# Earlier requests for merge weights and shifted copies, glu units by quarters, another load order and spare matmuls in a decoder layer kernel

### What does this kernel compute?

```python
h = rms_norm(x, norm_pre_w)
q, k, v, z_a, u_glu, z_c, ga, gc = split(h @ w_in)          # 2048 -> 11264 columns
o = diff_attention(rotary(q), rotary(k), v, lam)            # 8 heads, two softmax maps each
o = rms_norm(o, subln_w) * (1 - lam_init) * silu(z_a)
y_attn = o @ w_o_attn
u = u_glu + b_glu
u = u[..., :1024] * sigmoid(u[..., 1024:])
u = causal_depthwise_conv(u, w_dw, b_dw)                    # width 31
u = silu(layer_norm(u)) * silu(z_c)
y_conv = u @ w_pw2 + b_pw2
m = sigmoid(ga) * y_attn + sigmoid(gc) * y_conv
x = x + rms_norm(m @ w_out, norm_post_w)
```

### What does the change do?

- The first four gate panels (`f_load`) and the first merge weights (`wop_load`) are requested at the start of, or within, the last attention group, not behind it. Even cores request only the first merge weights there.
- `shift_load` of blocks 1 to 7 goes through ScalarE's queue on odd cores; that of block 0, and all on even cores, stays on SyncE's.
- `glu_mm` can take its two chains alternately by quarters of the features, calls a function in the middle (`mid`), and takes its PSUM banks from an argument.
- `own_sums` is split from `own_roots`, and halves, squares and sums of the second and third input groups are reordered; the order of the first nine glu units changes.
- The third input group is requested behind the second weight panel, ahead of the third.
- `spare` runs matmuls whose results nobody reads, at four places among the first units.

```diff
@@ -608,6 +608,8 @@
 
     def own_sums(g):
         sum_cols([So[:, c:c + 128] for c in tiles_of(g)], [('So', g)])
+
+    def own_roots(g):
         rsqrt(rgrp[:, g, :], bank(6, 3), 3, 1024.0 / D, 1e-6, [('ps', 6)], [('rgrp', g)])
         for i in range(3):
             t.op('dve', lambda e, i=i: e.tensor_scalar(out=dg[i], in0=ident, scalar1=rgrp[:, g, i:i + 1], scalar2=1024.0, op0=ALU.mult, op1=ALU.mult),
@@ -644,31 +646,42 @@
                  reads=[('ps', b)], writes=[('Rx', g)])
 
 
-    gpar = {}
-
-    def glu_mm(cc, g):
+    gbase = {}
+    gcnt = [0, 0]
+
+    def glu_mm(cc, g, base=None, quart=False, mid=None, spare=None):
+
         w, rw = panel(P_GLU + cc)
         c, n = H.xg[g]
-        par = len(gpar) % 2
-        gpar[cc, g] = par
-        for x in (1, 0):
-            for dc in range(16):
+        if base is None:
+            base = 2 * (gcnt[0] % 2)
+            gcnt[0] += 1
+        gbase[cc, g] = base
+        step = 4 if quart else 16
+        for k, (d0, x) in enumerate((d0, x) for d0 in range(0, 16, step) for x in (1, 0)):
+            for dc in range(d0, d0 + step):
                 t.op('pe', lambda e, dc=dc, x=x: e.matmul(
-                    bank(2 * par + x, n), lhsT=w[:, dc, 128 * x:128 * x + 128], rhs=hTo[:, dc, c:c + n],
-                    start=(dc == 0), stop=(dc == 15)), reads=[rw[dc // 4], ('hTo', g, dc // 4)], writes=[('ps', 2 * par + x)], sig=(dc == 15))
+                    bank(base + x, n), lhsT=w[:, dc, 128 * x:128 * x + 128], rhs=hTo[:, dc, c:c + n],
+                    start=(dc == 0), stop=(dc == 15)), reads=[rw[dc // 4], ('hTo', g, dc // 4)], writes=[('ps', base + x)], sig=(dc == 15))
+            if mid and k == (3 if quart else 0):
+                mid()
+            if spare and k in (1, 3, 5):
+                spare()
 
     def glu_ev(cc, g):
-        par = gpar[cc, g]
+        par = gcnt[1] % 2
+        gcnt[1] += 1
+        base = gbase[cc, g]
         c, n = H.xg[g]
         Rg = R1[:, c:c + n]
         tgv, tav = tg_b[par][:, 0:n], ta[par][:, 0:n]
         u0 = c + 32 - HALO
-        t.op('dve', lambda e: e.tensor_tensor(out=tgv, in0=bank(2 * par + 1, n), in1=Rg, op=ALU.mult),
-             reads=[('ps', 2 * par + 1), ('R1', g)], writes=[('tg', par)])
+        t.op('dve', lambda e: e.tensor_tensor(out=tgv, in0=bank(base + 1, n), in1=Rg, op=ALU.mult),
+             reads=[('ps', base + 1), ('R1', g)], writes=[('tg', par)])
         t.op('act', lambda e: e.activation(out=tgv, in_=tgv, func=AF.Sigmoid, bias=bglu[:, 8 + cc:9 + cc]),
              reads=[('tg', par), 'cf'], writes=[('tg', par)])
-        t.op('dve', lambda e: e.tensor_tensor(out=tav, in0=bank(2 * par, n), in1=Rg, op=ALU.mult),
-             reads=[('ps', 2 * par), ('R1', g)], writes=[('ta', par)])
+        t.op('dve', lambda e: e.tensor_tensor(out=tav, in0=bank(base, n), in1=Rg, op=ALU.mult),
+             reads=[('ps', base), ('R1', g)], writes=[('ta', par)])
         t.op('dve', lambda e: e.scalar_tensor_tensor(out=uT[:, cc, u0:u0 + n], in0=tav, scalar=bglu[:, cc:cc + 1],
                                                      in1=tgv, op0=ALU.add, op1=ALU.mult),
              reads=[('ta', par), ('tg', par), 'cf'], writes=[('uT', cc, g)])
@@ -678,7 +691,7 @@
     def shift_load(cc):
         v = io["usc"][cc].rearrange("(j c) n -> c j n", j=4)
         for i in range(4):
-            tok = t.dma('sp', u4[32 * i:32 * i + 32, :, 0:NU - 3], v[:, :, i:i + NU - 3], reads=[('usc', cc)], writes=[('u4', i)], key='u4')
+            tok = t.dma('act' if NX and cc else 'sp', u4[32 * i:32 * i + 32, :, 0:NU - 3], v[:, :, i:i + NU - 3], reads=[('usc', cc)], writes=[('u4', i)], key='u4')
         for i in range(4):
             t.lastw[('u4', i)] = tok
 
@@ -1116,53 +1129,80 @@
     for i in range(4, 8):
         x_load(i)
     wait_for('pool', [('xs', 5)])
-    load_upto(2)
+    load_upto(1)
     for i in range(4):
         own_run(i)
-    wait_for('sp', [('W', 2, 1)])
+    wait_for('sp', [('W', 1, 1)])
     for i in range(4):
         x_load(8 + i)
+    wait_for('pool', [('xs', 1)])
+    load_upto(2)
     t.dma('sp', cw, io["cw"], writes=['cw'], key='cw')
     if HALO == 0:
         t.op('dve', lambda e: e.memset(uT[:, :, 0:32], 0.0), writes=['uT0'])
+    def spare(k, q, b=5):
+
+        for x in range(k):
+            t.op('pe', lambda e: e.matmul(bank(b, 256), lhsT=hTo[:, 4 * q, 0:128], rhs=hTo[:, 4 * q, 0:256], start=True, stop=True),
+                 reads=[('hTo', 0, q)], writes=[('ps', b)], sig=(x == k - 1))
+    spare(14, 1)
+    glu_mm(0, 0, 0, quart=True)
     own_sums(0)
-    glu_mm(0, 0)
-    own_factors(0)
-    own_run(4)
-    own_run(5)
-    glu_ev(0, 0)
-    own_run(6)
-    own_run(7)
+    spare(6, 3)
+    own_half(4)
+    own_half(5)
+    own_roots(0)
+    own_half(6)
+    own_half(7)
+    own_sq(4)
+    own_sq(5)
     if NX:
         wait_for('sp', [('xs', 2)])
         for i in range(4):
             xt_load(i)
-    glu_mm(0, 1)
-    own_sums(1)
-    glu_mm(1, 0)
-    own_factors(1)
+    glu_mm(0, 1, 2, quart=True, spare=lambda: spare(3, 3))
+    own_factors(0)
+    glu_ev(0, 0)
+    own_sum(4)
+    own_sq(6)
+    own_sum(5)
+    own_sq(7)
+    glu_mm(1, 0, 0)
+    own_sum(6)
+    own_sum(7)
+    def sums1():
+        spare(10, 3, 7)
+        own_sums(1)
+    glu_mm(1, 1, 4, mid=sums1)
+    glu_ev(1, 0)
+    own_half(8)
+    own_half(9)
+    own_roots(1)
+    own_half(10)
+    own_half(11)
+    glu_mm(0, 2, 0, quart=True, mid=lambda: own_factors(1))
     glu_ev(0, 1)
-    glu_mm(1, 1)
-    glu_ev(1, 0)
-    glu_mm(2, 0)
+    glu_mm(2, 0, 2)
+    own_sq(8)
+    own_sq(9)
     glu_ev(1, 1)
-    own_run(8)
-    glu_mm(2, 1)
-    own_run(9)
+    own_sum(8)
+    own_sq(10)
+    own_sum(9)
+    own_sq(11)
+    glu_mm(2, 1, 4)
     glu_ev(2, 0)
-    own_run(10)
-    own_run(11)
-    glu_ev(2, 1)
+    own_sum(10)
+    own_sum(11)
     t.handover([('xs', k) for k in range(7)], all_s1 + all_s2 + [('yT', cc, g) for cc in range(8) for g in range(NG)])
     t.handover([('xsq', k) for k in range(2)], [('wdg', 0), ('wdg', 1), 'ysq'] + [('u4', i) for i in range(4)])
-    glu_mm(0, 2)
-    own_sums(2)
-    glu_mm(1, 2)
-    own_factors(2)
+    glu_mm(1, 2, 2, mid=lambda: own_sums(2))
+    glu_ev(2, 1)
+    own_roots(2)
+    glu_mm(2, 2, 4, mid=lambda: own_factors(2))
     glu_ev(0, 2)
     shift_load(0)
     wd_build(0)
-    glu_mm(2, 2)
     glu_ev(1, 2)
     own_cols()
     if NX:
@@ -1202,7 +1242,7 @@
          reads=['cf'], writes=['bpw2x'])
     t.handover([('xs', 7)], [('oz', i, h) for i in range(NT) for h in range(8)])
     t.handover([('ta', 0), ('ta', 1), ('tg', 0), ('tg', 1)], [('zat', 0), ('zat', 1)])
-    zb = Banks([0, 1, 2, 3])
+    zb = Banks([2, 3, 0, 1])
     own_units = units(NX // 128, NK)
     zu = [(g, u) for g in range(4) for u in own_units]
     for n, (g, u) in enumerate(zu):
@@ -1270,6 +1310,12 @@
     for u in units(0, NK):
         for f in v_unit(0, u, kb):
             f()
+    def f_load(n):
+        load_panel(P_F + n, n % 4)
+
+    def wop_load(pi):
+        t.dma('pool', wopb[pi % 2].rearrange("p w a n -> p (w a n)"), io["wop"][pi], writes=[('wop', pi % 2)], key=('wop', pi % 2))
+
     att = att_stream()
     fb = Banks([6, 7])
     per = len(pairs) // 4
@@ -1277,6 +1323,10 @@
         fill = []
         if g == 3:
             t.handover(oth_res + lnbuf + ['cw', ('lj', 0), ('lj', 1)], ozT_all + [('wop', 0)] + ([('wop', 1)] if NX else []))
+            f_load(0)
+            f_load(1)
+            for k in range(2 if NX else 1):
+                wop_load(k)
         turns = [f for h in range(6) for f in oz_turns(h, fb)]
         for what in H.fill[g]:
             if what[0] == 'v':
@@ -1286,10 +1336,14 @@
                 zcu = [(cc, k) for cc in what[1:] for k in range(NG)]
                 for n, (cc, k) in enumerate(zcu):
                     fill += zc_pieces(cc, k, fb)
+                    if (cc, k) == (5, NG - 1):
+                        fill.append(lambda: f_load(2))
                     if g == 3 and n >= 2:
                         for _ in range(-(-len(turns) // (len(zcu) - n))):
                             fill.append(turns.pop(0))
         assert g < 3 or not turns
+        if g == 3:
+            fill.append(lambda: f_load(3))
         weights = [1.0 for pr in pairs[per * g:per * g + per] for y in range(2 if pr[6] else 1)]
         total = sum(weights[:-3])
         done, got = 0, 0.0
@@ -1312,23 +1366,12 @@
         run_first(lazy)
 
 
-    def f_load(n):
-        load_panel(P_F + n, n % 4)
-
-    def wop_load(pi):
-        t.dma('pool', wopb[pi % 2].rearrange("p w a n -> p (w a n)"), io["wop"][pi], writes=[('wop', pi % 2)], key=('wop', pi % 2))
-
     def woutA_load(q4):
         t.dma('pool', woutA[:, 4 * q4:4 * q4 + 4, :].rearrange("p a n -> p (a n)"), io["wout"][q4], writes=[('woutA', q4)], key=('woutA', q4))
 
     def woutB_load(q4):
         t.dma('pool', wring[:, 4096 * q4:4096 * (q4 + 1)], io["wout"][4 + q4],
```

(8 more changed lines are left out.)

### Where does the old version spend its time?

How to read it: one execution, slowest core, us unless ns; L and a number is a source line. 1 busy time by engine, 2 the same in 40 slices (tenths; PEclk the granted TensorE clock), 3 DMA queues, 4 the chain that set the end, 5 groups by cost and what they waited for, 6 DMA issues and landing times.

```text
span 1169.9 us, 22516 instructions; the slowest of 8 cores (1162.9 to 1169.9 us)
## 1 busy us (share of the span) xinstructions
PE 1092.9 (93%) x8326; PEld 664.6 (57%) x8326; DVE 520.5 (44%) x1180; ACT 397.2 (34%) x567; POOL 119.0 (10%) x212
## 2 busy tenths in 40 slices
PE   0798999889999999999999999879999999999997
PEld 0466667655655587766766765435555555554443
DVE  3573566567754112355364364514333333331444
ACT  3342445543111016666666666511111111110211
POOL 0211111111000000011010001301101111000000
PEclk9899999999999999999999999879999999999999
DMA  6969787859543342032020000394368754637443
GB/s 149 210 160 176 163 178 165 179 129 188 120 93 76 76 96 37 28 63 46 19 64 27 2 27 2 38 180 66 56 96 144 137 91 85 121 73 173 151 145 143
DMA packets 56085, 121.98 MB, mean 104 GB/s; under 512 B 6048, under 2 KB 21664, under 8 KB 52896
## 3 DMA queue, kind: packets, MB, share of 16 engines
q0 software_dynamic: 27648, 62.93, 32.8%
q1 hardware_dynamic: 27744, 56.81, 16.0%
q10 hardware_dynamic: 576, 0.70, 0.2%
HBM read 168.05 MB, written 15.27 MB: 157 GB/s over the span
## 4 chain that ended last, share of the span: by engine, by line
PE 84%; DMA 5%; issue 3%; DVE 3%; ACT 3%; SPq 0%; POOL 0%; DVEq 0%; ACTq 0%; POOLq 0%
PE ps L1352 16%; PE ps L823 14%; PE ps L777 11%; PE ps L1417 8%; PE ps L942 7%; PE ps L656 7%; PE ps L911 5%; PE ps L1076 4%; PE ps L1367 4%; PE ps L1356 4%; DMA r<-usc 2%; PE ps L700 2%; DMA hTx<-wop 2%; DMA r<-xf 1%; DMA usc<-uT 1%
## 5 line engine op out<-in xcount | busy, mean ns | idle before, releaser
L918 ACT ACTIVATE r<-ps 128x1024 bf16<-128x1024 f32 (+2 forms) x192 | 185.9, 980 | 109.8 <-PE ps L911 106.1
L1352 PE MATMUL ps<-hTo,wring 128*128 128x448 bf16 x1024 | 205.5, 360 | 5.6 <-DMA wring<-wp 5.6
L164 POOL DMA_DIRECT2D wring<-wp x176 | 93.6, 550 | 701.9 <-PE ps L1352 196.4
L1352 PEld LDWEIGHTS ps<-hTo,wring 128*128 128x128 bf16 x1024 | 101.3, 99 | 104.7 <-issue 14.2
L942 PE MATMUL ps<-r 128*128 128x129 bf16 x1456 | 118.2, 220 | 6.0 <-DVE r L991 1.5
L656 PE MATMUL ps<-hTo,wring 128*128 128x320 bf16 (+1 forms) x768 | 111.4, 308 | 9.6 <-ACT hTo L552 4.0
L1374 ACT ACTIVATE zoz<-zoz 128x448 f32<-128x448 f32 x64 | 36.8, 576 | 237.8 <-DVE zoz L1373 237.8
L942 PEld LDWEIGHTS ps<-r 128*128 128x128 bf16 x1456 | 94.9, 97 | 29.0 <-issue 17.0
L777 PE MATMUL ps<-wring,hTo 128*128 128x256 bf16 x896 | 105.9, 273 | 0.3 <-PE ps L911 0.3
L656 PEld LDWEIGHTS ps<-hTo,wring 128*128 128x128 bf16 x768 | 77.4, 102 | 42.6 <-issue 13.9
L823 PE MATMUL ps<-hTo,wring 128*128 128x448 bf16 x512 | 98.3, 352 | 0.0
(11 more groups left out here) (131 smaller groups left out, 1054.3 us busy)
## 6 DMA issues: line engine op xcount, KB each, us to landing
wring<-wp POOLq DMA_DIRECT2D x176, 256.0 KB, 7.5
r<-xf SPq DMA_DIRECT2D x28, 320.0 KB, 4.3
hTx<-wop POOLq DMA_DIRECT2D x8, 1024.0 KB, 15.5
r<-usc SPq DMA_DIRECT2D x32, 231.2 KB, 8.3
hTo<-xr SPq DMA_DIRECT2D x7, 1024.0 KB, 8.4
r<-xf SPq DMA_DIRECT2D x7, 640.0 KB, 9.2
r<-ks SPq DMA_DIRECT2D x8, 512.0 KB, 4.3
r<-wout POOLq DMA_DIRECT2D x4, 1024.0 KB, 18.1
```

Of the source, the lines that this page charges most:

```text
L164: eng.dma_start(out=it[1][0], in_=it[1][1]).then_inc(self.dsem[it[2]], 16)
L918: t.op('act', lambda e: e.activation(out=et[:, :, 0:w], in_=src, func=AF.Exp, scale=0.125), reads=[('ps', pb), ('ps', pb + 1)], writes=[(' ...
L1352: t.op('pe', lambda e, dc=dc, k=k, w=w: e.matmul(bank(b0 + k, n), lhsT=w[:, dc, cs], rhs=hTo[:, dc, HALO + c0:HALO + c0 + n], start=(dc == ...
```

### How long did it take before?

| | before |
|---|---|
| time, median of 3 runs | 1173.33 us (1170.3 to 1328.04) |
| time of the profiled execution | 1171.47 us |
| its span on the slowest core, core 3 | 1169.9 us |
| spans of the even cores | 1162.9 to 1166.8 us |
| spans of the odd cores | 1165.2 to 1169.9 us |
| TensorE busy, core 3 | 1092.9 us (93%) |
| VectorE, ScalarE, GpSimd busy | 44%, 34%, 10% |
| mean granted clock, core 3 | 0.980 |
| DMA, mean | 104 GB/s |

### What happened to the run time?

Change in run time: -1.3%.

| | before | changed |
|---|---|---|
| time, median | 1171.82 us | 1156.56 us (1155.01 to 1157.26) |
| ratio, 95% interval | 1 | 0.9866 [0.9847, 0.9885] |
| span of the profiled execution | 1169.9 us (core 3) | 1154.9 us (core 7) |
| odd cores' spans, mean | 1167.5 us | 1147.8 us |
| from attention's last matmul to the third gate unit of the merge, odd cores | 34.8 to 39.2 us | 21.1 to 22.8 us |

The account below looks back on a forecast made before the run. TensorE was taken to set the pace on the odd, slowest cores; 18 us at the merge's start, 6 in the front and 5 at the seventh convolution sum to 29 from 1173, about 1146 us, range 1134 to 1159.

Parts of the forecast that it names:

- My sum: Gains at the merge's start, front and seventh convolution: 29 us from 1173, less on even cores, about 1146 us.
- the merge's start: From attention's last matmul to the first undisturbed unit: 39.2 us becomes about 21 with early-requested weights, 18 us less.
- the front: Input groups before the first convolution: the third group's factors, and the convolution following them, come 6 us earlier.
- the copies by ScalarE's queue: Seventh convolution: its 3.19 us wait and its slow run, 4.90 instead of 3.23 us, both go; 5 us less.
- the loss that I had put at half a unit and 3 us: Front: third group's factors stand half a unit later and spare matmuls add about 3 us, against some 10 us advance.
- The even cores: Whole span: they gain less, lacking moved copies and with a smaller merge share; about 15 us in the rival case.
- that rival: Front gives nothing; even cores, gaining about 15 us, set the end at 1157 us; within 2% given 0.38.

### Why was the prediction right in direction and too large?

**The main cause.** The kernel is faster because the first gate panels and merge weights are requested inside the last attention group. With that edit alone it took 1154.48 us against 1172.38 before, ratio 0.9862 [0.9819, 0.9905], as much as the whole change (0.9866); without it, all else changed, it took 1166.13 us, ratio 0.9935 [0.9913, 0.9956]. My sum had 18 us for the merge's start, 6 for the front and 5 for the copies by ScalarE's queue. On the slowest core the first came as forecast, the front gave about 3, and the copies cost 5 to 7.

**The merge's start: right.** I predicted that the 39.2 us from attention's end to the third gate unit on core 3 become about 21, 18 us less. They became 21.1 us on core 3; over the odd cores 34.8 to 39.2 became 21.1 to 22.8, 15 us less in the mean. These are the waits for weights on core 3 before, behind a first one of 2.43 us, and the granted clock of the first 20.6 us after attention's end (0.59, the third number from the end of the last line):

```profile
758.60 3.14 PE L1352 MATMUL ps<-hTo,wring 128*128 128x448 bf16 x8 [1.10 <-DMA wring<-wp]
762.20 1.65 PE L1352 MATMUL ps<-hTo,wring 128*128 128x448 bf16 x4 [0.46 <-DMA wring<-wp]
765.44 5.86 PE L1352 MATMUL ps<-hTo,wring 128*128 128x448 bf16 x16 [1.59 <-DMA wring<-wp]
774.07 2.95 PE L1356 MATMUL ps<-uT,hTx 128*128 128x448 bf16 x8 [2.77 <-DMA hTx<-wop]
...
753.40:774.00 20.60, 12.31 (x33) 4.00 (x32) 8.91 (x37) 0.00 (x0) 7.76 (x15) 0.59 1.05 165
```

So 8.4 of the 39.2 us were listed waits for weights (2.43, 1.10, 0.46, 1.59 and 2.77 us). Most of the rest of the 18 us is that the same matmuls ran longer: 29.6 us by the rows of core 3 before, 20.1 in the changed kernel. TensorE was busy for 12.3 of those 20.6 us at 0.59 of full speed, so at 1.2 GHz for most of that stretch; in the changed kernel the granted clock on core 3 is 1.00 there. Counting the waits alone would have given half the gain.

**The copies by ScalarE's queue: wrong, and with the wrong sign.** I counted 5 us won, because the seventh convolution on core 3 waited 3.19 us for its copy behind SyncE's other requests and then ran 4.90 instead of 3.23 us. The copies by ScalarE cost 6.9 us in the changed kernel (1151.71 to 1158.62 side by side on one chip, intervals apart) and 5.2 us on top of the early weights alone (1154.48 to 1159.66, intervals overlapping). The even cores, whose copies don't move, differ by under 1 us in both pairs. The step that failed was to take a request on ScalarE's queue for one without a queue ahead of it. ScalarE runs its own program in order too. The copy may start as soon as the convolution before it ends, as SyncE's requests 0.1 us after that end show, but on ScalarE its request stands behind the evacuation of that convolution, and the evacuation behind squares and halves for the other tokens that wait for VectorE. In the traces of the odd cores the copies for the second to sixth convolutions are asked for 1.0 us after the convolution before them ends, not 0.1; the one for the seventh 5.4 us in the mean of the sixteen odd cores of four kernels, not 2.9 as in the sixteen with SyncE's queue. The Trainium skill ("PSUM — Partial Sum Buffer", section "Engine vs sequencer instructions") says that ScalarE's queue is strict first in, first out; the trace agrees, with an evacuation on core 3 that starts 6 us behind its convolution and a request 2.2 us behind that. It also says ("DMA: Bandwidth & Descriptors", section "Issuing engines are not separate DMA queues") that requests from several engines run on the same DMA engines and save only the time to issue them; no run here tests that by itself.

That the requests came late is shown; that this lateness is the whole price is not. With the old front and the early weights, TensorE's listed waits for copies after the first convolution and up to the eighth came to 2.0 us in the mean of the odd cores with SyncE's queue and to 6.7 with ScalarE's, and that stretch grew from 121.0 to 125.6 us. In the changed kernel these waits are no longer with ScalarE's queue (4.1 and 4.9 us in two traces) than with SyncE's (4.0 and 6.1), and the stretch took 123.8 and 124.1 us against 121.9 and 122.8. In the changed kernel without the early weights, with ScalarE's queue too, they were 7.5 us and the stretch 127.2, so one trace is a poor measure of either. A rival stands untested beside the lateness: the four requests of a copy hold ScalarE itself, for 3.00 us on core 3 at the seventh convolution's copy.

A second reason for the miss: I read the wait from core 3 alone. On core 7 the seventh convolution waited for nothing before (there the sixth had waited 3.42 us and taken 6.11), and with the change it waits 6.74 us and takes 5.25 us instead of 3.22. That core ends last in the profiled execution.

**The front: a part of its size, and wrong in its mechanism.** I predicted that the third group's factors come 6 us earlier and carry the first convolution with them. The second group's first unit did end 9.6 us earlier on core 3 (51.1 to 41.5), but the factors came 0.2 us earlier in the mean of the odd cores. On core 3, 39.4 us lie between the two, 30.4 before: half a unit more, the first group's factors and a batch of ten spare matmuls now stand there, and the rest is waits for VectorE and matmuls that took longer. That is the loss that I had put at half a unit and 3 us. The first convolution starts 3.7 us earlier all the same, because the way from the factors to it is shorter: 22.6 instead of 26.1 us. These are the requests on core 3 for a weight panel (by GpSimd) and for the copy of the first block (by SyncE), before:

```profile
91.14 1.59 POOL L164 DMA_DIRECT2D wring<-wp  x3 [7.06 <-PE ps L656]
...
93.56 2.45 SPq L164 DMA_DIRECT2D r<-usc  x4
```

And in the changed kernel:

```profile
85.27 2.11 POOL L164 DMA_DIRECT2D wring<-wp  x4 [4.01 <-PE ps L663]
...
92.76 2.01 SPq L164 DMA_DIRECT2D r<-usc  x4
```

From its request to the convolution the copy takes 10.4 instead of 14.6 us on core 3, and 10.6 to 13.5 instead of 13.8 to 14.7 on the other odd cores; the panel is now asked for well ahead of it. That the panel is what slowed the copy is read from these times and was not tried by itself.

A further 4.1 us, which I had missed, come between the eighth convolution and the sums of the other tokens (67.8 to 63.7 us). The z_attn units take their banks in another order, and two waits of the layer norm's sums for ScalarE are gone. Core 3 before and in the changed kernel:

```profile
243.53 0.99 PE L727 MATMUL ps<-r,small 128*128 128x448 f32 x2 [0.94 <-ACT r L795]
246.60 2.49 PE L727 MATMUL ps<-r,small 128*128 128x448 f32 x6 [2.08 <-ACT r L795]
...
236.15 3.17 PE L740 MATMUL ps<-r,small 128*128 128x448 f32 x8
```

The three traced kernels with the old order took 67.8 to 68.1 us there in the mean of the odd cores, the five with the new one 63.3 to 63.9; the order came with the front in each and was not tried alone. With the copies on SyncE's queue the front is worth 3 us on the slowest core (1154.48 to 1151.40, intervals overlapping), 5.3 in the mean of the odd cores and 7.6 in that of the even. Its parts (the order of loads and units, the units by quarters, the spare matmuls) were only run together.

**The even cores: wrong, without effect.** My way to a time of 1157 us was that the front gives nothing and the even cores, gaining 15 us, set the end. The sum was off by itself: 15 us less than the slowest even core's 1166.8 us is a span of some 1152. They gained 27 us in the mean (1166.0 to 1138.5), 19.4 of it by the early weights alone. The time came out near 1157 by another way, the odd cores 1 and 7, so that it agrees with that rival, and lies in my range, partly by luck.

**The sum.** In terms of the slowest core: early weights -17.9, front -3.1, copies +5.2 gives -15.8, and -15.3 was measured. My sum had -18, -6 and -5. But these terms depend on the order in which the parts are added: the front and the copies without the early weights gave -6.2, where +2.1 would be expected from the others. On the even cores the parts do add: -19.4 by the early weights alone and -7.9 by all else without them, and -27.5 was measured for both. Nor is it the merge's start that changes its worth: from attention's end to the third unit the early weights alone took the odd cores' mean from 37.0 to 21.5 us, and on top of the rest from 37.3 to 21.9. So what fails to add lies elsewhere on the odd cores. Their waits for copies differ from core to core, and their spans differ from run to run: by up to 7.5 us between the odd cores of one execution of the changed kernel without the early weights, up to 12.7 in the changed kernel, and up to 16.5 in it with the copies on SyncE's queue. What makes them differ is not settled, nor how the 4 to 5 us that the copies cost the odd cores divide among the convolutions: on one chip the way from the sixth to the seventh took 21.5 us with ScalarE's queue and 22.0 with SyncE's, and the profiled difference lay mostly on core 1, which took 201.2 us from the first convolution to the factors of the other tokens and not 195.3, half of it at the sums of the other tokens.

### What carries over to other kernels?

At a seam between two stages, ask for the next stage's first weights while the last one still runs, and price the seam from the last clean instruction before to the first clean one after it, since the lower clock behind the waits can cost as much as the waits. Before a transfer is moved to a less busy engine's queue, read what stands ahead of the request in that engine's program: an engine that was 34% busy here asked 5.4 us late, in the mean, for the copy that counted. And read a wait on all cores that could end last, not on the one that did.

### What was not expected of the hardware?

The size of the clock's part on core 7: at the merge's start TensorE ran 42 matmuls in 24 us at granted clocks of 0.69 and 0.87 while it waited for weights, and 91 in 15.5 us at 1.00 once it did not. Not expected, and not explained: after the last heads' transposes, with idle gaps of 0.74 and 1.21 or 1.22 us, the next 16 matmuls took 4.87 us on cores 5 and 7 of the changed kernel and 3.19 on cores 1 and 3.
